# Keys and values of the first memory attention layer as three rounded products of split weights and rows

### What does this kernel compute?

```python
def _memory_cross_attention(hq, hm, wq, wkv, q_g, k_g, wo):
    q = _rmsnorm((hq @ wq).reshape(b, s, MEM_HEADS, MEM_HEAD_DIM), q_g)
    k, v = jnp.split((hm @ wkv).reshape(b, m, MEM_HEADS, 2 * MEM_HEAD_DIM), 2, axis=-1)
    k = _rmsnorm(k, k_g)
    sc = jnp.einsum('bqhd,bmhd->bhqm', q, k).astype(jnp.float32) * (MEM_HEAD_DIM ** -0.5)
    p = jax.nn.softmax(sc, axis=-1)
    o = jnp.einsum('bhqm,bmhd->bqhd', p.astype(v.dtype), v).reshape(b, s, D_MODEL)
    return o @ wo
```

### Which lines change?

In the first memory layer the raw products become three rounded ones. The memory rows are split once (two copies on ScalarE, two subtractions on VectorE), and each of the four slabs is split in two halves on ScalarE and VectorE. The halves of slabs 2 and 3 and of the first `sbg_out` slab are placed between the units of the attention, and the second `sbg_out` slab is split by ScalarE after the attention in place of during it. The second memory layer keeps its raw products. `ew` moves to another place in the arena.

```diff
--- before.py
+++ after.py
@@ -298,13 +298,15 @@
 
         sbg_slabs = [("sbg_in", n, 0) for n in range(5)]
 
+        memory_slabs = [("xkv0", n, 0) for n in range(4)]
+
         def mem_slabs(layer):
             return [(f"xq{layer}", n, 0) for n in range(2)]
 
         def out_slabs(name):
             return [(name, n, 0) for n in range(2)]
 
-        for names in (mlp_slabs("mlp0"), mlp_slabs("mlp0c"), mlp_slabs("mlp1"), ffn_slabs("pre0"), sbg_slabs, out_slabs("sbg_out"), mem_slabs(0), out_slabs("xo0"), ffn_slabs("post0"),
+        for names in (mlp_slabs("mlp0"), mlp_slabs("mlp0c"), mlp_slabs("mlp1"), ffn_slabs("pre0"), sbg_slabs, memory_slabs, out_slabs("sbg_out"), mem_slabs(0), out_slabs("xo0"), ffn_slabs("post0"),
                       ffn_slabs("pre1"), mem_slabs(1), out_slabs("xo1"), ffn_slabs("post1")):
             for name in names:
                 split_at[name] = len(split_at)
@@ -2767,7 +2769,7 @@
         eu = area(3072, 2, 512)
         eg = area(4096, 2, 512)
         e_gain, e_bias = area(6144, 512), area(6656, 512)
-        ew = area(7168, 8, P)
+        ew = area(9216, 8, P)
         ewT = area(8192, 8, P)
         esq = area(9216, 2, 512)
 
@@ -2826,19 +2828,21 @@
                     act.wait_ge(*when(("sbg", "full", n, j)))
                     nc.scalar.copy((eq, ek)[n][:, j, :], psum[:, j, 0:256]).then_inc(*up(act, ("read", ("sbg", n, j))))
                 high_act(act, sbg_slabs[n + 2])
+            mem_high_act(act)
             for i, n in enumerate((2, 3, 4)):
                 stage(act, "even")
                 for t in range(2):
                     act.wait_ge(*when(("sbg_in", "full", n, t)))
                     nc.scalar.activation((ev, eu, eg)[i][:, t, :], psum[:, 4 + (2 * i + t) % 4, :],
                                                 ACT.Copy if n == 2 else ACT.Gelu_apprx_tanh).then_inc(*up(act, ("read", ("sbg_in", n, t))))
-                if n == 2:
-                    high_act(act, sbg_slabs[4])
+                high_act(act, (sbg_slabs[4:] + memory_slabs)[i])
 
         def even_gate_dve(dve):
             low_slabs(dve, sbg_slabs[1:2])
             norm_dve(dve, "xm0", cx, 256, gain("xmem_mem", 0))
-            low_slabs(dve, sbg_slabs[2:])
+            low_slabs(dve, sbg_slabs[2:4])
+            mem_low_dve(dve)
+            low_slabs(dve, sbg_slabs[4:] + memory_slabs[:1])
             angles_dve(dve)
             stage(dve, "even")
             for b in range(2):
@@ -2872,6 +2876,7 @@
                 dve.wait_ge(*latest(dve))
             for m in range(2):
                 mem_out_dve(dve, 0, m)
+            low_dve(dve, memory_slabs[1], 0)
             stage(dve, "even")
             for t in range(2):
                 dve.wait_ge(*when(("mixed", "full", t)))
@@ -2885,6 +2890,7 @@
                 dve.wait_ge(*when(("gated", "turned", t)))
                 nc.vector.tensor_copy(hT[:, 4:8, P * t:P * t + P],
                                              psum[:, 4 + t, :].rearrange("p (f t) -> p f t", f=4)).then_inc(*up(dve, ("read", ("gatedT", t))))
+            low_dve(dve, memory_slabs[1], 1)
 
         def even_gate_pe(pe, queue):
             stage(pe, "even")
@@ -2938,10 +2944,10 @@
                     out_high_act(act, "sbg_out", 4, 4)
                 if i % 4 == 3:
                     out_high_act(act, "sbg_out", i // 4, 1)
-                if i in (6, 8, 10, 12):
-                    n, half_ = divmod(i // 2 - 3, 2)
-                    high_act(act, ("sbg_out", n, 0), (half_,))
-                    stage(act, "stick")
+                for name, first in ((("xkv0", 2, 0), 0), (("xkv0", 3, 0), 5), (("sbg_out", 0, 0), 10)):
+                    if i in (first, first + 1):
+                        high_act(act, name, (i - first,))
+                        stage(act, "stick")
 
             for step, i in unit_tick(16, sigmoids, None, lambda i: att_probsT(act, "sb", sb_units, i), out):
                 step(i)
@@ -2973,8 +2979,9 @@
                     out_low_dve(dve, "sbg_out", 4, 4)
                 if i in (8, 14):
                     out_low_dve(dve, "sbg_out", i // 6 - 1)
-                if i in (11, 12):
-                    low_dve(dve, ("sbg_out", 0, 0), i - 11)
+                for name, first in ((("xkv0", 2, 0), 4), (("xkv0", 3, 0), 9), (("sbg_out", 0, 0), 14)):
+                    if i in (first, first + 1):
+                        low_dve(dve, name, i - first)
                 stage(dve, "stick")
             mem_out_dve(dve, 0, 7)
             for k in (2, 3):
@@ -3206,18 +3213,44 @@
             nc.gpsimd.dma_start(cx[:, :, :], a["mem_2"][0].rearrange("(t p) d -> p t d", p=P))\
                 .then_inc(landing("mem"), 16)
 
+        mem_high = (area(10240, 4, 256, rounded=True), area(7168, 4, 256, rounded=True))
+
+        def mem_high_act(act):
+            stage(act, "mem")
+            for half_ in range(2):
+                act.wait_ge(*when(("read", ("xm0", 2 * half_ + 1))))
+                nc.scalar.copy(mem_high[half_], hT[:, 4 * half_:4 * half_ + 4, 256:512]).then_inc(*up(act, ("mem high", half_)))
+
+        def mem_low_dve(dve):
+            stage(dve, "mem")
+            for half_ in range(2):
+                rows = slice(4 * half_, 4 * half_ + 4)
+                dve.wait_ge(*when(("mem high", half_)))
+                nc.vector.tensor_tensor(hT_parts[:, rows, 256:512], hT[:, rows, 256:512], mem_high[half_].bitcast(F32),
+                                        ALU.subtract).then_inc(*up(dve, ("mem low", half_)))
+
         def mem_matmuls(pe, l):
 
             for n in range(4):
+                w = (f"xkv{l}", n, 0)
                 for i in range(2):
                     for k in range(KT):
                         stage(pe, "mem")
-                        s = slab(pe, (f"xkv{l}", n, 0))
                         if k == 0:
                             pe.wait_ge(*bank(6 + i, (f"xkv{l}", n, i)))
-                        pe.wait_ge(*when(("read", (f"xm{l}", k // 2))))
-                        ins = nc.tensor.matmul(psum[:, 6 + i, :], hT[:, k, 256 + P * i:256 + P * i + P], s[:, k, :],
-                                               start=(k == 0), stop=(k == KT - 1))
+                        tile = slice(256 + P * i, 256 + P * i + P)
+                        if l:
+                            s = slab(pe, w)
+                            pe.wait_ge(*when(("read", (f"xm{l}", k // 2))))
+                            ins = nc.tensor.matmul(psum[:, 6 + i, :], hT[:, k, tile], s[:, k, :],
+                                                   start=(k == 0), stop=(k == KT - 1))
+                        else:
+                            pe.wait_ge(*when(("mem low", k // 4)))
+                            pe.wait_ge(*when(("low", w, k // 4)))
+                            y = (mem_high[k // 4][:, k % 4, P * i:P * i + P], hT_parts[:, k, tile])
+                            for j, (s, q) in enumerate(parts(w)):
+                                ins = nc.tensor.matmul(psum[:, 6 + i, :], y[q], s[:, k, :],
+                                                       start=(k == 0 and j == 0), stop=(k == KT - 1 and j == 2))
                         if k == KT - 1:
                             ins.then_inc(*up(pe, (f"xkv{l}", "full", n, i)))
                             if i:
@@ -3480,6 +3513,7 @@
             norm_out_act(act, "mix0")
             even_in_act(act)
             stick_act(act)
+            high_act(act, ("sbg_out", 1, 0))
             for t in range(2):
                 squares_act(act, "xx0", "sbg_out", 0, t)
             high_ahead(act, "mem0")
```

### Where does the old version spend its time?

How to read it: one execution, slowest core, us unless ns; L and a number is a source line. 1 busy time by engine, 2 the same in 40 slices (tenths; PEclk the granted TensorE clock), 3 DMA queues, 4 the chain that set the end, 5 groups by cost and what they waited for, 6 DMA issues and landing times. The chain is left out here.

```text
span 3201.2 us, 55621 instructions
## 1 busy us (share of the span) xinstructions
PE 2993.6 (94%) x24656; PEld 2360.7 (74%) x24656; DVE 1740.7 (54%) x2730; ACT 1084.4 (34%) x1704; POOL 314.9 (10%) x421
## 2 busy tenths in 40 slices
PE   7999988899998978898989999999899999998999
PEld 3864335899985458888949989865799897455898
DVE  3334367656555057877736555545655554565553
ACT  2233302334331234434223343423443333143432
POOL 2320011000000032322310000000000000200000
PEclk9999999999999989999989999999999999999999
DMA  8332534355553010000044555533255554413353
GB/s 259 102 106 105 184 130 139 126 184 184 189 176 125 27 28 3 3 3 3 7 155 161 193 169 181 189 134 132 79 170 180 166 182 172 147 64 131 103 183 137
DMA packets 250489, 409.30 MB, mean 128 GB/s; under 512 B 10455, under 2 KB 103016, under 8 KB 250120
## 3 DMA queue, kind: packets, MB, share of 16 engines
q1 hardware_dynamic: 245128, 390.39, 36.0%
q0 software_dynamic: 5120, 15.35, 1.9%
HBM read 400.67 MB, written 2.95 MB: 126 GB/s over the span
## 5 line engine op out<-in xcount | busy, mean ns | idle before, releaser
L350 DVE TENSOR_TENSOR ring_parts<-ring,arena_parts 128x2048 fp32r<-128x2048 f32 (+1 forms) x262 | 580.2, 2255 | 276.7 <-ACT arena_parts L343 274.2
L343 ACT CAST arena_parts<-ring 128x2048 fp32r<-128x2048 f32 (+1 forms) x262 | 480.4, 1885 | 522.0 <-PE psum L2718 229.5
L2718 PE MATMUL psum<-arena_parts 128*128 128x256 f32 x2816 | 512.2, 285 | 2.7 <-DVE arena_parts L575 1.7
L2718 PEld LDWEIGHTS psum<-arena_parts 128*128 128x128 f32 x2816 | 443.4, 194 | 4.0 <-DVE arena_parts L575 2.8
L2718 PE MATMUL psum<-arena_parts,ring_parts 128*128 128x256 f32 x1408 | 400.4, 284 | 0.0
L387 PE MATMUL psum<-arena_parts 128*128 128x512 f32 x1024 | 326.8, 393 | 2.0 <-DVE arena_parts L575 2.0
L2718 PEld LDWEIGHTS psum<-arena_parts,ring_parts 128*128 128x128 f32 x1408 | 272.6, 194 | 0.0
L1754 PE MATMUL psum<-arena_parts 128*128 128x512 f32 x768 | 236.7, 389 | 0.0
L387 PEld LDWEIGHTS psum<-arena_parts 128*128 128x128 f32 x1024 | 193.9, 190 | 42.9 <-DVE arena_parts L575 2.7
L387 PE MATMUL psum<-ring_parts,arena_parts 128*128 128x512 f32 x560 | 219.6, 392 | 0.0
L812 PE MATMUL psum<-ring,arena 128*24 128x512 f32 (+2 forms) x384 | 185.6, 617 | 2.4 <-DMA ring<-in_ada_w 2.4
(11 more groups left out here) (474 smaller groups left out, 5665.6 us busy)
## 6 DMA issues: line engine op xcount, KB each, us to landing
ring<-in_mlp_w SPq DMA_DIRECT2D x48, 2048.0 KB, 8.3
ring<-in_ada_w SPq DMA_DIRECT2D x24, 2048.0 KB, 7.9
ring<-in_ffn_pre_w_gu SPq DMA_DIRECT2D x44, 1024.0 KB, 7.4
ring<-in_ffn_post_w_gu SPq DMA_DIRECT2D x44, 1024.0 KB, 7.0
ring<-in_ffn_pre_w_down SPq DMA_DIRECT2D x8, 2048.0 KB, 8.0
ring<-in_xmem_wkv SPq DMA_DIRECT2D x8, 2048.0 KB, 8.0
ring<-in_ffn_post_w_down SPq DMA_DIRECT2D x8, 2048.0 KB, 7.9
ring<-in_ab_w_in SPq DMA_DIRECT2D x7, 2048.0 KB, 7.8
```

The source lines that it names most:

```text
L343: nc.scalar.copy(high_view(name)[:, k, :], raw_view(name)[:, k, :]).then_inc(*up(act, ("high", name, h)))
L350: nc.vector.tensor_tensor(low_view(name)[:, k, :], raw_view(name)[:, k, :], high_view(name).bitcast(F32)[:, k, :], ALU.subtract)\
L2718: ins = nc.tensor.matmul(psum[:, b, 256 * j:256 * j + 256], s[:, k, at:at + P], x_parts[q][:, k, :], start=(k == 0 and i == 0), stop=(k == ...
```

### How fast was the old version?

| what | value |
|---|---|
| median time of three runs | 3206.11 us |
| the profiled execution's own time | 3202.98 us |
| its span | 3201.2 us |
| PE busy | 2993.6 us (94%) |
| DVE busy | 1740.7 us (54%) |
| ACT busy | 1084.4 us (34%) |
| mean granted TensorE clock | 0.964 |
| L3219, the raw products of both memory layers | 125.5 us busy, x256 |

### What happened to the run time?

Run time stayed within half a per cent, down by 0.26%.

The changed kernel took 3197.0 us (median of seven runs, 3195.41 to 3200.31) against 3205.58 us for the kernel before beside it (seven runs, 3203.29 to 3208.75): 8.6 us less, a ratio of 0.9974 with a 95% interval of 0.9963 to 0.9985. It is faster: by 0.26% at the median, with an interval from 0.15% to 0.37%, so 0.2% itself lies inside the interval.

A forecast was written before the change was run, and what follows sets the result against it. TensorE was taken to set the pace where the change acts. Gains of 10 and 2.5 us less losses of 0.5 and 1.5 us gave about 10.5 us saved: 3195.6 us, range 3191 to 3202.

The forecast's parts named there:

- the steps inside the attention: 44 first-layer memory steps between attention units: two units fall from 8.16 to 6.7 us, about 10 us gained.
- The start of the attention: A slab half on VectorE at the attention's start delays its first unit by about half a microsecond.
- The 20 steps ahead of the attention: Memory steps before the attention: 3.5 us gained at most, about 2.5 us arriving because of the gate's normalisation.
- The late second `sbg_out` slab: Split only after the attention, so VectorE ends 1 to 2 us later before the next normalisation; 1.5 us lost.
- The other side that the prediction feared: VectorE's halves delay eight places about 2 us each, clock follows: 4 us lost, 3210 us; slower by over 0.2%: 0.05.

### Why was the prediction right?

3195.6 us was forecast and 3197.0 us measured; the direction and the cause were right, and three of the four sizes were off. The four sizes were 10 us gained in the attention (7.34 measured), 2.5 us gained ahead of it (3.48), 0.5 us lost at its start (2.20) and 1.5 us lost after it (1.47). Their sum was 3.35 us too high, and that the forecast of the time still came within 1.4 us is partly luck: the median fell by 8.6 us while the region that the change touches gave 7.15 us in the profiles.

**The main cause.** The kernel is faster because a step of the first memory layer's key and value product costs TensorE less, and TensorE sets the pace there. Three rounded products of 128x512 take 0.68 us, one fp32 product 0.86 us. With every split, wait and place of the change kept and only the fp32 product put back, the kernel took 3207.6 us against 3197.0 us. All of the gain is in that price. The rest of the change gains nothing: 3207.6 against 3205.54 us for the kernel before, with an interval of -0.03% to +0.16%, and 4.3 us more in the region that the change touches (2.20 us at the attention's start, 1.46 us after it, 0.64 us between, where one fill at the low clock took 4.50 us against 3.86).

**The step that was mis-sized most: the steps inside the attention.** The prediction gave 10 us for the 44 memory steps there. The stretch from the third score product, the first one that waits for ScalarE's sigmoids, to the first product of `sbg_out` became 7.34 us shorter (63.62 to 56.28 us). The error was in how a fill was priced, that is the three memory steps that TensorE takes between two units. For the raw fill it took the length of the row, 2.84 us, for the new one a bare 3 x 0.68 us and a little. From its first product to the attention's next product the raw fill takes 2.77 us (2154.62 to 2157.39) and the new one 2.26 us (2169.04 to 2171.30). In the new one there are 0.33 us to the second product and 0.32 us behind the last, where products inside a fill are 0.23 us apart. Entering and leaving a fill cost about 0.2 us together in both kernels (2.77 less 3 x 0.86, 2.26 less 3 x 0.68), so nothing is saved there. Two units save 1.02 us (8.16 to 7.14 us), not 1.46 us.

**The start of the attention.** The prediction gave half a microsecond for the slab half that VectorE subtracts there; it cost 2.20 us (TensorE's idle time before the third score product was 1.93 us before and 4.13 us after). It took the subtraction to run beside the transition, but ScalarE's table load (1.28 us) waits for two columns that VectorE writes after the subtraction (2.28 us), so the three run one after the other. With the subtraction moved behind the columns, TensorE's idle time went from 4.13 back to 1.93 us. Little of that reached the end: 0.57 us was left at the first product of `xq0`, since TensorE's granted clock of 0.50 didn't end earlier for the earlier start, and 0.43 us went into a longer wait for VectorE, now at that subtraction. Another profile, of a kernel that differs from the changed one only behind the attention, gives 1.1 us left, so the 0.57 us carries about half a microsecond of scatter.

**The 20 steps ahead of the attention.** 2.5 us were expected to arrive and 3.48 us did (21.62 to 18.14 us from the transposes behind the last `sbg_in` product to the gate's transposes, 2119.80 to 2141.42 before and 2121.64 to 2139.78 after). The prediction took the gate's normalisation on VectorE for the bound there. It didn't bind: it ended at 2133.01 and TensorE took the gate's products at 2133.44, right behind the sixteenth step.

**The late second `sbg_out` slab.** About 1.5 us of loss was predicted and 1.47 us measured (32.79 to 34.26 us from `sbg_out` to `xq0`), and TensorE's idle time before the next normalisation grew from 2.83 to 4.33 us. With VectorE's 1.39 us wait for ScalarE filled by the squares of the keys, that idle time fell to 2.86 us. This step was right, cause and size.

**The sum.** 3.48 - 2.20 + 7.34 - 1.47 = 7.15 us in the region that the change touches; the predicted sum was 10.5 us. The medians differ by 8.6 us, with an interval of 4.8 to 11.9 us that holds 7.15 us, so the rest needs no cause of its own and none is shown. The two spans differ by 7.5 us, because the changed kernel's profile reached the region 1.84 us late and got 2.2 us back behind it. Of the 1.84 us, 0.19 us were there at 2056 us; the rest arose between there and 2076 us, ahead of any changed instruction. Between 2062 and 2076 us this execution had a granted clock of 0.82 and the one of before 0.97.

```profile
2062.00:2076.00 14.00, 14.00 (x99) 14.00 (x99) 8.36 (x11) 8.21 (x14) 1.24 (x2) 0.82 0.24 67
```

```profile
2062.00:2076.00 14.00, 14.00 (x116) 14.00 (x117) 9.83 (x15) 10.00 (x15) 1.24 (x2) 0.97 0.33 72
```

Above is the window of the changed kernel, below that of the kernel before: TensorE is busy for all of both, with 99 and 116 matmuls. The other side that the prediction feared, that VectorE's new halves would stall each of their places in the attention, happened at the attention's start alone, as said above. Further in it didn't: in 25 us in the middle of the attention TensorE is busy for all 25.00 at clock 1.00, with VectorE now at 18.25 and ScalarE at 14.07 (15.42 and 10.12 in such a stretch before):

```profile
2167.00:2192.00 25.00, 25.00 (x111) 16.77 (x110) 18.25 (x41) 14.07 (x34) 0.00 (x0) 1.00 0.41 153
```

### What carries over to other kernels?

Where TensorE is busy without a gap, price a step by the distance between starts, and price the edges of a short fill on both sides of the comparison: here they didn't shrink with the step (about 0.2 us a fill for either product). Hidden work for another engine is free only where that engine owes nobody a small result. Ahead of inserting a 2 us instruction, look at what tiny instruction stands behind it and who waits for that, a table load above all.

### What did the runs show of the hardware?

An earlier restart didn't bring the full clock back earlier. After the idle stretch at the attention's start the granted clock was 0.50, the level of 1.2 GHz. With the third score product 24.16 us after the transposes that follow the last `sbg_in` product, the full clock was back 30.8 us after them in one profile and 32.0 us in another, of a kernel that differs only behind the attention. With the third score product at 21.93 us it was back at 32.0 us as well. The work from the third to the fifth score product took 7.70, 8.22 and 8.91 us in these three, 0.43 us of the last in a longer wait for VectorE.

So the clock's return differs by about 1.2 us between executions of the same instructions, and that alone moved the first product of `sbg_out` by 0.54 us (80.44 against 80.98 us). Ahead of the region, behind the normalisation that ends near 2062 us, the same code had the low clock for longer in one execution than in the other, which cost about 1.65 us. Gains of 1 to 2 us that are won by shortening an idle stretch can therefore disappear, and a single profile can't price them.
